# Feed-forward part of a decoder layer: all columns of the down product by seven products, gate and up of one half pair in one bank

### Which function is being tuned?

```python
def swiglu_ffn(xn, w_gate, w_up, w_down):
    return (jax.nn.silu(xn @ w_gate) * (xn @ w_up)) @ w_down

x = x + hybrid_mixer(...)
x = x + swiglu_ffn(rms_norm(x, norm_ffn[l]), w_gate[l], w_up[l], w_down[l])
# x (1, 2048, 1024), w_gate and w_up (1024, 2816), w_down (2816, 1024)
```

### What does the change do?

- The down product of the first ten pairs is made by seven products of 128 x 128 with 128 x 512 over all 1024 columns; the eleventh is direct. The sums of weight blocks double in width, and are split into high and low in two steps (the fourth sum, the first three). Each of the seven products has a bank.
- A piece of gate and up holds one half of a pair (128 hidden channels), gate and up over all eight chunks of D, and both go to one bank, gate left, up right. From the third pair on, that is always bank 4. Such a piece is loaded from two pieces in DRAM, in runs of 512 bytes, by two DMAs.
- TensorE does half 0 of gate and up, products 1 to 4 of the pair before, half 1, products 5 to 7.
- From the third pair on, gate and up read y already multiplied by the RMS factors: y is kept turned, multiplied by the row of factors, and split again while the first two pairs run. ScalarE then takes gate (with SiLU) and up out of the bank, and VectorE no longer scales them.
- GpSimd sums the weights of the first two pairs. For the ten pairs, the quarter of a down piece that is used only in sums is not split.

The core of the diff:

```diff
-BY_SEVEN = PAIRS - 2
-HALF_BANK = 256
+BY_SEVEN = PAIRS - 1
...
+def split_part(i):
+    return slice(BANK if i in [down_piece(p) for p in range(BY_SEVEN)] else 0, PIECE)
...
# bank_uses()
-    order[0] = [...] + ["y0a", "ry", "m12", "d00"]
-    order[6] = [...] + [f"G{p}" for p in range(PAIRS) if p != 1]
-    order[7] = [...] + [f"U{p}" for p in range(PAIRS) if p != 1]
+    order[0] = [...] + ["y0a", "M1"]
+    order[4] = [...] + ["attn10", "mem10", "GU1_0"]
+    order[4] += [f"GU{p}_{k}" for p in range(2, PAIRS) for k in range(2)] + ["d11"]
+    order[6] = [...] + ["G0", "M5"]
...
# loads
-                    sp.dma_start(m.raw[:, i % RAW_SLOTS, :], d["pieces"][i]).then_inc(s.raw_in[i % RAW_SLOTS], 16)
+                    to, loaded = m.raw[:, i % RAW_SLOTS, :], s.raw_in[i % RAW_SLOTS]
+                    if i in PART_OF:
+                        p, k = PART_OF[i]
+                        for h in range(2):
+                            half = d["pieces"][host_piece(p) + h].rearrange("p (j q) -> p j q", q=2 * P)[:, :, k * P:(k + 1) * P]
+                            part = to[:, h * PIECE // 2:(h + 1) * PIECE // 2].rearrange("p (j q) -> p j q", q=P)
+                            sp.dma_start(part, half).then_inc(loaded, 16)
+                    else:
+                        sp.dma_start(to, d["pieces"][FROM.get(i, i)]).then_inc(loaded, 16)
...
# TensorE
+                def gate_up_part(p, k):
+                    i, use = gu_piece(p, k), U[f"GU{p}_{k}"]
+                    wait_split(pe, i)
+                    use.wait_free(pe)
+                    yh, yl = (m.yh, m.yl) if p == 1 else (m.ynh, m.ynl)
+                    for w in range(2):
+                        for c in range(DC):
+                            if (p, k, w) == (2, 0, 0) and c % 2 == 0:
+                                pe.wait_ge(s.ynl_ready, c // 2 + 1)
+                            at = slice((2 * c + w) * P, (2 * c + w + 1) * P)
+                            done = three_passes(pe, use[:, w * TOK:(w + 1) * TOK], weights(m.wh, i)[:, at], weights(m.wl, i)[:, at],
+                                                yh[:, c, :], yl[:, c, :], w == 0 and c == 0, w == 1 and c == DC - 1)
+                    done.then_inc(use.filled, 1)
...
-                    down_bank(p, 0, 1)
...
+                        done = three_passes(pe, use[:, :], of_h[0], of_h[1], of_w[0], of_w[1],
+                                            p == 0, p == BY_SEVEN - 1 and k in (1, 5, 6, 7))
...
                 gate_up(0, 1, "G", 1)
+                y_rstd_row()
                 gate_up(0, 1, "U", 0)
                 gate_up(0, 1, "U", 1)
-                for p in range(1, PAIRS):
-                    (gate and up of p, the row of factors in pair 1, down of p - 1)
-                down(PAIRS - 1)
+                gate_up_part(1, 0)
+                gate_up_part(1, 1)
+                products(0, (1, 2, 3, 4, 5, 6, 7))
+                for p in range(2, PAIRS - 1):
+                    gate_up_part(p, 0)
+                    products(p - 1, (1, 2, 3, 4))
+                    gate_up_part(p, 1)
+                    products(p - 1, (5, 6, 7))
+                gate_up_part(PAIRS - 1, 0)
+                products(PAIRS - 2, (1, 5, 6, 7))
+                gate_up_part(PAIRS - 1, 1)
+                products(PAIRS - 2, (2, 3, 4))
+                last_down(0, 0, 0)
...
+                last_down(1, 1, 1)
...
# ScalarE
+                def take_gate_up(p, k):
+                    use = U[f"GU{p}_{k}"]
+                    use.wait_full(act)
+                    act.wait_ge(s.hid_ready, hid_count(p - 1, k))
+                    act.activation(m.sg[:, k, :], use[:, 0:TOK], ACT.Silu)
+                    act.activation(m.us[:, k, :], use[:, TOK:2 * TOK], ACT.Copy).then_inc(use.emptied, 1)
...
+                for p in range(2, PAIRS):
+                    if p > 2:
+                        take_gate_up(p - 1, 1)
+                        high_hidden(p - 1)
+                    high(down_piece(p - 1))
+                    high_h_sums(p - 1)
+                    if p < PAIRS - 1:
+                        high_w_sums(p - 1, FOURTH_SUM)
+                        high(gu_piece(p, 1))
+                        take_gate_up(p, 0)
+                        high_w_sums(p - 1, THREE_SUMS)
+                        high(gu_piece(p + 1, 0))
...
# VectorE
+                def norm_y(j):
+                    dve.wait_ge(s.yT_kept, len(SPLIT_Y))
+                    two = m.yT[:, 2 * j:2 * j + 2, :]
+                    dve.tensor_tensor(two, two, row(), ALU.mult).then_inc(s.yT_normed, 1)
...
+                for p in range(2, PAIRS - 1):
+                    if p > 2:
+                        hidden(p - 1, 1)
+                        sum_hidden(dve, steps, p - 1)
+                        low_hidden(p - 1)
+                    low(down_piece(p - 1))
+                    low_h_sums(p - 1)
+                    low_w_sums(p - 1, True)
+                    low(gu_piece(p, 1))
+                    hidden(p, 0)
+                    low_w_sums(p - 1, False)
+                    sum_weights(dve, steps, p)
+                    low(gu_piece(p + 1, 0))
...
# GpSimd
+                sum_weights(pool, steps, 0)
                 refine("y")
-                sum_weights(pool, steps, 0)
                 sum_hidden(pool, steps, 0)
+                sum_weights(pool, steps, 1)
```

More of the change, by code:

```diff
@@ L69, with host_piece, columns_of, down_block @@
 CHUNK = PIECE // 4
+PART_OF = {gu_piece(p, k): (p, k) for p in range(1, PAIRS) for k in range(2)}
+def host_piece(p):
+    return FIRST_GU + 2 * p if p < 2 else FIRST_GU + 5 + 3 * (p - 2)
+FROM = {down_piece(p): host_piece(p + 1) + 2 for p in range(1, PAIRS - 1)}
+def split_part(i):
+    return slice(BANK if i in [down_piece(p) for p in range(BY_SEVEN)] else 0, PIECE)
+def columns_of(n):
+    return slice((1 - n) * BANK, (2 - n) * BANK)
+def down_block(c, n):
+    return slice(c * D + columns_of(n).start, c * D + columns_of(n).stop)
+def hid_count(p, k):
+    return p + 1 if p < 2 else 2 * p - 1 + k
+def w_split(p, fourth):
+    return 2 * p + (1 if fourth == (p < BY_SEVEN - 1) else 2)
 def highs_after(i):
@@ L142, in bank_uses @@
     order = {b: [] for b in range(8)}
[L143 to L150, removed]
+    order[0] = ["x1a", "a0", "qT0"] + [f"p{j}" for j in range(0, 12, 2)] + ["y0a", "M1"]
+    order[1] = ["x1b", "q1", "qT1"] + [f"p{j}" for j in range(1, 12, 2)] + ["y0b", "M2"]
+    order[2] = ["x2a", "m0a", "m1a", "kv0", "h1", "pv0", "pv1", "mpv0", "mpv1", "y1a", "M3"]
+    order[3] = ["x2b", "m0b", "m1b", "kv1", "c1", "stat_conv", "stat_attn0", "stat_attn1", "stat_mem0", "stat_mem1", "y1b", "M4"]
+    order[4] = ["x0a", "q2", "mqT"] + [f"s{j}" for j in range(0, 12, 2)] + ["attn10", "mem10", "GU1_0"]
+    order[4] += [f"GU{p}_{k}" for p in range(2, PAIRS) for k in range(2)] + ["d11"]
+    order[5] = ["x0b", "rB"] + [f"s{j}" for j in range(1, 12, 2)] + ["attn11", "mem11", "ry", "GU1_1", "M7"]
+    order[6] = ["a1", "h0", "b0", "conv00", "conv01", "attn00", "mem00", "G0", "M5"]
+    order[7] = ["a2", "kT", "c0", "kmT", "b1", "conv10", "conv11", "attn01", "mem01", "U0", "M6"]
     return order
-SEVEN = ["m12", "m12", "m34", "m34", "m56", "m56", "m7"]
+LAST_IN = {(0, 0): "M2", (0, 1): "M3", (1, 0): "M4", (1, 1): "d11"}
 def three_passes(pe, out, sh, sl, mh, ml, start, stop):
@@ L316, in build @@
         ends = {1: "a0", 3: "q2", 5: "kv1", 6: "c0", 7: "c1", 8: "b1", 9: "conv11", 10: "attn10", 11: "attn11", 12: "mem11"}
-        ends.update({gu_piece(p, 1): f"U{p}" for p in range(PAIRS)})
+        ends[gu_piece(0, 1)] = "U0"
+        ends.update({gu_piece(p, k): f"GU{p}_{k}" for p in range(1, PAIRS) for k in range(2)})
         counted = [i for i in range(PIECES) if i not in ends]
@@ L330, in raw_count @@
         def raw_count(i):
-            return 16 * (i // RAW_SLOTS + (1 if i % RAW_SLOTS >= CHUNKED else 0))
+            return sum(32 if j in PART_OF else 16 for j in range(CHUNKED, i + 1) if j % RAW_SLOTS == i % RAW_SLOTS)
         def weights(a, i):
@@ L347, in sum_weights @@
             if p:
-                engine.wait_ge(s.wsl_ready, p)
+                engine.wait_ge(s.wsl_ready, 2 * p)
+            else:
+                U["mpv1"].wait_full(engine)
             raw = m.raw[:, i % RAW_SLOTS, :]
-            b11, b12, b21, b22 = (raw[:, at:at + HALF_BANK] for at in (0, HALF_BANK, D, D + HALF_BANK))
+            b11, b12, b21, b22 = (raw[:, down_block(c, n)] for c in range(2) for n in range(2))
             t1, t2, t3, t4 = (m.ws[:, k, :] for k in range(4))
@@ L676, in gate_up @@
                         done.then_inc(use.filled, 1)
-                    elif half == 0 and which == "U" and k == 1:
+                    elif which == "U" and k == 1:
                         done.then_inc(s.piece_used, 1)
@@ L686, in y_rstd_row @@
                     last.then_inc(use.filled, 1)
[L688 to L699, removed]
@@ L727, in a, with products @@
+                def products(p, which):
```

(201 more changed lines are left out.)

182 lines of the change are left out of this document (68 added, 114 removed).

### Where does the old version spend its time?

How to read it: one execution, slowest core, us unless ns; L and a number is a source line. 1 busy time by engine, 2 the same in 40 slices (tenths; PEclk the granted TensorE clock), 3 DMA queues, 4 the chain that set the end, 5 groups by cost and what they waited for, 6 DMA issues and landing times.

```text
span 305.3 us, 5294 instructions; the slowest of 8 cores (304.6 to 305.3 us)
## 1 busy us (share of the span) xinstructions
PE 299.0 (98%) x2100; PEld 271.2 (89%) x2100; DVE 234.9 (77%) x342; ACT 183.0 (60%) x278; POOL 29.3 (10%) x75
## 2 busy tenths in 40 slices
PE   8899999999999999999999999999999999999995
PEld 7688887899777788999999999999999999999984
DVE  0788864989888488759979696969698896967943
ACT  1579978896997959467373645544553637355300
POOL 1001052023312220360000000000000000000000
PEclk9999999999999999999999999999999999999999
DMA  6999993475006252553555547455546365460003
GB/s 126 291 371 327 354 339 134 148 208 195 2 2 205 72 179 99 206 208 137 194 220 195 219 143 249 160 179 174 203 160 254 137 236 178 166 246 4 0 2 137
DMA packets 8664, 53.91 MB, mean 177 GB/s; under 512 B 1088, under 2 KB 1216, under 8 KB 2880
## 3 DMA queue, kind: packets, MB, share of 16 engines
q1 hardware_dynamic: 8640, 53.57, 50.5%
HBM read 52.52 MB, written 1.05 MB: 175 GB/s over the span
## 4 chain that ended last, share of the span: by engine, by line
PE 94%; DMA 3%; DVE 1%; ACT 1%; SPq 0%; issue 0%; ACTq 0%
PE bank L159 27%; PE bank L160 27%; PE bank L161 27%; DMA weights_raw<-in_pieces 3%; PE bank L568 2%; PE bank L579 2%; PE bank L426 2%; PE bank L460 2%; PE bank L456 1%; PE bank L458 1%; PE bank L593 1%; PE bank L606 1%; PE bank L620 0%; DVE y_low L1383 0%; ACT y_high L1038 0%; DVE x_then_y L1594 0%
## 5 line engine op out<-in xcount | busy, mean ns | idle before, releaser
L886 ACT ACTIVATE weights_high<-weights_raw 128x2048 fp32r<-128x2048 f32 x44 | 84.1, 1916 | 60.0 <-PE bank L161 59.7
L1211 DVE TENSOR_TENSOR weights_low<-weights_raw,weights_high 128x2048 fp32r<-128x2048 f32 x44 | 101.0, 2296 | 9.8 <-ACT weights_high L886 9.8
L159 PE MATMUL bank<-y_high,weights_high 128*128 128x256 f32 x352 | 99.2, 282 | 0.5 <-DVE y_low L1383 0.5
L160 PE MATMUL bank<-y_low,weights_high 128*128 128x256 f32 x352 | 98.9, 281 | 0.0
L161 PE MATMUL bank<-y_high,weights_low 128*128 128x256 f32 x352 | 98.9, 281 | 0.0
L159 PEld LDWEIGHTS bank<-y_high,weights_high 128*128 128x128 f32 x352 | 66.3, 188 | 1.1 <-issue 0.7
L160 PEld LDWEIGHTS bank<-y_low,weights_high 128*128 128x128 f32 x352 | 66.3, 188 | 0.4
L161 PEld LDWEIGHTS bank<-y_high,weights_low 128*128 128x128 f32 x352 | 66.3, 188 | 0.0
L159 PE MATMUL bank<-weights_high,hid_high 128*128 128x512 f32 (+1 forms) x70 | 25.6, 366 | 0.0
L160 PE MATMUL bank<-weights_low,hid_high 128*128 128x512 f32 (+1 forms) x70 | 25.6, 366 | 0.0
L161 PE MATMUL bank<-weights_high,hid_low 128*128 128x512 f32 (+1 forms) x70 | 25.5, 365 | 0.0
(11 more groups left out here) (251 smaller groups left out, 562.0 us busy)
## 6 DMA issues: line engine op xcount, KB each, us to landing
weights_raw<-in_pieces SPq DMA_DIRECT2D x44, 1024.0 KB, 6.1
weights_raw<-in_pieces SPq DMA_DIRECT2D x4, 512.0 KB, 11.1
mask<-in_masks SPq DMA_DIRECT2D x1, 1536.0 KB, 16.6
x_then_y<-in_x SPq DMA_DIRECT2D x2, 512.0 KB, 7.7
mem_rows<-in_mem SPq DMA_DIRECT2D x2, 512.0 KB, 15.5
out<-x_then_y SPq DMA_DIRECT2D x4, 256.0 KB, 2.0
halo_rows<-in_x SPq DMA_DIRECT2D x1, 512.0 KB, 10.2
ident<-in_ident SPq DMA_DIRECT2D x1, 64.0 KB, 1.8
```

The costliest lines, as they stand in the source:

```text
L159: pe.matmul(out, sh, mh, start=start, stop=False)
L160: pe.matmul(out, sh, ml, start=False, stop=False)
L886: act.activation(weights(m.wh, i), m.raw[:, i % RAW_SLOTS, :], ACT.Copy).then_inc(s.high_ready, 1)
L1211: dve.tensor_tensor(weights(m.wl, i), m.raw[:, i % RAW_SLOTS, :], weights(m.wh, i), ALU.subtract).then_inc(s.low_ready, 1)
```

### How long did it take before?

| | before |
|---|---|
| device time, median of 2 runs | 308.34 us (307.84 to 308.85) |
| profiled execution: device time / span of its slowest core | 307.32 us / 305.3 us |
| TensorE matmul (PE) busy | 299.0 us, 98% of the span |
| VectorE (DVE) busy | 234.9 us, 77% |
| ScalarE (ACT) busy | 183.0 us, 60% |
| GpSimd (POOL) busy | 29.3 us, 10% |
| granted TensorE clock, all cores | 0.997 to 1.000 of full speed |
| DMA: bytes, mean rate | 53.91 MB, 177 GB/s |
| share of the chain that ended last: PE | 94% |

### What did the forecast say?

The prediction took TensorE to bound the kernel where the change acts: 308.3 us before, less 3.9 of matmuls, plus 1.3 of TensorE waits in the first pairs and at the end, gives 305.7 us, range 303.8 to 309.2.

### Did it help?

Run time went up by 1.1%.

The changed kernel takes 311.11 us (median of 11 runs, 310.61 to 311.74) against 307.55 us before (10 runs): a ratio of 1.0114, 95% interval 1.0098 to 1.013. It is slower by 1.1%, where -0.9% was forecast, and lies outside the range of 303.8 to 309.2 us. Some executions of any kernel here have cores at a mean clock of about 0.91, whatever the kernel (one of the 10 before, at 333.41 us); the other device times are of executions without such cores, and spans and rows are of other cores.

What follows compares the result with a forecast made beforehand.

Steps and rivals of the forecast that it cites:

- TensorE bounds the steady pairs and only columns count: Steady pairs: TensorE busy throughout, matmul cost proportional to columns; a pair's changed matmuls go from 5.25 to 4.90 us.
- matmuls save 3.9 us in all: Down products of ten pairs: 3.2 us saved over nine pairs and 0.7 in the tenth, together -3.9 us.
- VectorE follows in the steady state with 14.6 us of 16.1: Steady pairs: VectorE's work becomes about 14.6 us of a new 16.1 us pair, keeping up with little to spare.
- TensorE waits 1.3 us in the first pairs and at the end: First two pairs and end: 5.5 us of added operations for normalising and splitting y; TensorE waits estimated at 1.3 us.
- the row of factors is wanted earlier: First two pairs: the row of y factors is needed sooner than before; no separate size given.
- the 512-byte loads are absorbed by the raw slots: Weight loads: 512-byte runs may land later, but four raw slots hold most of a period; no time added.
- The strongest way to the other side: Steady pairs: VectorE cannot hold 16.1 us, TensorE stalls 0.9 us or more each, 315 us; slower by over 2% had 0.07.

### Why was the prediction wrong?

Main cause: the four weight sums of the second pair, twice as wide as a pair's were and given to GpSimd, run beside VectorE exactly when VectorE has to split y, a hidden block and the next pieces. They stretch one operation of VectorE from 2.28 to 3.08 us and three from 0.68 to 1.77, about 4.1 us in its order, and TensorE stands still for 4.1 us between 142 and 162 us on all cores. With these sums cut to 8 columns the kernel took 0.995 of the time before in place of 1.011, and the stall was gone. This stall takes back the whole saving of 4.1 us in matmuls; that the kernel is slower than before comes from a second loss, at the row of RMS factors and by the clock behind it: 0.8 us in all on the core that lost least and 2.3 and 1.7 us on the slowest.

- *That TensorE bounds the steady pairs and only columns count*: right. A pair went from 16.58 to 16.24 us, 0.35 forecast.
- *That matmuls save 3.9 us in all*: right, 4.1 us from the spans on core 7. All of it was given back.
- *That VectorE follows in the steady state with 14.6 us of 16.1*: right, 14.2 of 16.2 with no wait of TensorE.
- *That TensorE waits 1.3 us in the first pairs and at the end*: this step failed. It was 4.1 us in the first products and 0.8 to 2.3 at the row of RMS factors, and nothing new at the end. The estimate added the new operations of VectorE at the lengths that they have alone, and counted GpSimd's sums as free. VectorE's own extra operations did fit: with GpSimd's sums nearly gone there was no stall in the products. The sums of the second pair did not fit for nothing on either engine: made by VectorE, they left a stall of 2.3 us, and the kernel took 1.002 of the time before.
- *That the row of factors is wanted earlier* was seen and not priced. TensorE asks for it after 72 of the first pair's 96 gate and up matmuls, where it used to ask 12 into the second pair. The refinement of the factors, four steps of 0.19 us of which the first took 1.70 on six of eight cores, now comes after the first pair's sums on GpSimd. These last 7.2 to 9.5 us, where four of 1.3 us each would be 5.2: one or two of them in four took 3.2 to 3.4 us beside VectorE. Putting the refinement ahead of these sums didn't help (its first step took 1.70 us, until VectorE's low part ended, and the wait was 1.7 us on every core), nor did asking for the row 24 matmuls later (the wait was gone, but TensorE's stall in the products grew from 4.1 to 6.9 us or more). No single edit took this wait away without a price, and what would is open.
- *Not foreseen*: after the wait, the granted clock is at half for a while on some cores. In the profiled execution the core with the longest gap (2.38 us between matmul starts) fell to 0.89 and 0.83 in the two stretches of 6 us around it, which cost 1.7 us. Of 96 core spans, 34 had a mean clock of 0.995 or less (in the kernel before, 9 of 204), with a median of 308.7 us against 306.5 for the rest, and the metric is the slowest of eight. Not all of them need come from this wait: of the two such cores in the profiled execution, one had its spell at 7.6 us. With the row asked for 24 matmuls later, none of 32 did.
- *That the 512-byte loads are absorbed by the raw slots*: right for the stall in the products, which stayed at 4.1 us when each piece came in one transfer of 8 KB runs. The runs of 512 bytes did keep the DMA engines busier (56.0 to 57.8% of the span against 50.2 to 51.3%). Whether they lengthen the wait for the factors on some cores, or bring on the low clock, is open: without them one execution took 309.1 us, 2.0 less, and none of 36 cores had a low clock.
- *The strongest way to the other side*, that VectorE can't hold a steady pair, didn't happen. The kernel got slower through the start of the stage.

On the slowest core, from the first gate and up matmul to the last matmul: 184.2 us before, - 4.1 of matmuls, + 4.1 in the products, + 2.3 at the factors, + 1.7 of clock, less 0.2 from rounding and small gaps of before, is 188.0 us. The forecast had 1.3 us in place of 4.1 + 2.3 + 1.7 = 8.1.

### What carries over to other kernels?

Before work is given to an idle engine, see what runs beside it: GpSimd's four sums cost VectorE 4.1 us of its own time, where doing them itself took 2.8, and the kernel with VectorE doing them had 1.8 us less stall and was 2.9 us faster. Price a change of stage at its start and not only in its steady pairs: the saving was spread over ten pairs, and one handover of 20 us took it back. In a kernel whose time is that of the slowest of eight cores, a wait that differs from core to core counts by its longest, and by the clock behind it.

### What did the runs show of the hardware?

- A VectorE operation on two SBUF inputs beside a GpSimd operation takes 1.77 us in place of 0.68 (128x512), and GpSimd's takes up to 3.2 in place of 1.3. Even a two-column step of GpSimd took 1.70 us in place of 0.19 while VectorE made a low part of 2.29 us.
- VectorE's operations that read one input from a bank were not drawn out: y_low of 128x128 stayed at 0.34 us beside GpSimd's sum at 120.7 to 122.7 us. The Trainium skill, "SBUF — State Buffer", section "Who interferes with whom", says that a VectorE instruction with at most one SBUF input, outside the two-port modes, doesn't contend with GpSimd; 0.34 us beside the sum agrees. Yet VectorE's scaling of a 128x128 unit matrix by a factor per partition, with one SBUF input of that width, took 1.27 us beside a sum of GpSimd of 1.26 us, and 0.28 without a sum beside it; whether it ran in such a mode no run shows.
- Four of six gaps of 2.06 to 2.38 us between matmuls, in the profiled executions of the changed kernel and of those with the second pair's sums cut or made by VectorE, were followed by a spell at half clock (the level of 1.2 GHz); the other two, of 2.15 and 2.21 us, were not.
- Transfers of 512 KB in runs of 512 bytes landed in 5.7 to 7.0 us (medians of eight cores), and whole pieces of 1 MB in runs of 8 KB in 5.1 to 6.1 (six cores). With five times the packets (47,385 and 8,664) the DMA engines were busy for 56.0 to 57.8% of the span, against 50.2 to 51.3%.
